# Order of coefficient rounding, coefficient products and the first tail rows in the second expert table

## What was changed

ScalarE rounds a coefficient quad ahead of the weight tile of the same step instead of behind it. VectorE multiplies the two quads of a block in steps 4 and 5 instead of 3 and 4. No tail row is added in steps 0 and 1 of the table; rows 0 and 1 are added in step 2, rows 2 and 3 in step 3, and from there one row a step as before.

```diff
@@ -1582,12 +1582,12 @@
             for B in range(N_BLOCKS):
                 for p in range(8):
                     n = E_V + 8 * B + p + 2
-                    if n < E_END:
-                        round_e(n)
                     if B < N_BLOCKS - 1 and p == 6:
                         round_c(2 * B + 2)
                     if B and p == 0:
                         round_c(2 * B + 1)
+                    if n < E_END:
+                        round_e(n)
             act.wait_ge(x_done, 3)
             norm_act(act, "final", Y, Z)
 
@@ -2127,6 +2127,12 @@
                     dve.wait_ge(y_full, 8 * seg + d + 1)
                     nc.vector.tensor_tensor(dst, dst, psum[:, d, 0:ND], ALU.add).then_inc(y_free, 1)
 
+            def tail_rows(m):
+
+                if m < 2:
+                    return range(0)
+                return range(m - 2 + min(m - 2, 2), m - 1 + min(m - 1, 2))
+
             for B in range(N_BLOCKS):
                 more = B < N_BLOCKS - 1
                 for half in range(2):
@@ -2142,9 +2148,10 @@
                             dve.wait_ge(x_moved, 48)
                         if m % 8 == 3 or m == 8 * N_BLOCKS - 1:
                             sums((m + 1) // 8)
-                        tail_add(m)
-                        if more and (m % 8 == 3 or m % 8 == 4):
-                            coefficients(2 * B + 2 + (m % 8) // 4)
+                        for k in tail_rows(m):
+                            tail_add(k)
+                        if more and (m % 8 == 4 or m % 8 == 5):
+                            coefficients(2 * B + 2 + m % 8 - 4)
             for c in range(4):
                 dst = Y[:, 4 * c:4 * c + 4, ND:NT]
                 dve.wait_ge(tail_T, c + 1)
```

## The program it belongs to

```
def peer_block(xb, w_q, sub_keys, u_tab, v_tab):
...
    gate = jax.nn.softmax(best, axis=-1)
    u = jnp.take(u_tab, eidx, axis=0)
    hid = jax.nn.gelu(jnp.einsum('nd,nhkd->nhk', xb, u.astype(xb.dtype)).astype(jnp.float32))
    coef = (gate * hid).astype(xb.dtype)
    return jnp.einsum('nhk,nhkd->nd', coef, jnp.take(v_tab, eidx, axis=0).astype(xb.dtype))
```

## The kernel as it stood

| | before |
|---|---|
| time, median of 3 runs (lowest to highest) | 5631.81 us (5627.09 to 5633.05) |
| the profiled execution's own time | 5631.95 us |
| its span | 5630.4 us |
| PE busy (share of the span) | 5447.6 us (97%) |
| DVE busy | 2964.7 us (53%) |
| ACT busy | 1533.7 us (27%) |
| first and last start of the second table's matmuls (L1197) | 4380.3 and 5584.6 us |
| PE idle there until DVE's e_lo (L1910) | 35.3 us, 21 times |
| DVE's wait for the gates of a quad (L2092) | 63.5 us, 14 times |
| DVE's wait for the first gathered row (L2118) | 17.5 us, once |

### One profiled run, no edit

The page is one execution under the profiler, slowest core; times in us unless marked ns, Lnnn a source line. Parts: engine busy times, 40 slices in busy tenths (PEclk is TensorE's granted clock), DMA queues, the critical chain, the costliest instruction groups (busy, mean ns, idle before and its releaser), DMA issues.

```text
span 5630.4 us, 78752 instructions
## 1 busy us (share of the span) xinstructions
PE 5447.6 (97%) x33527; PEld 5082.9 (90%) x33527; DVE 2964.7 (53%) x4099; ACT 1533.7 (27%) x1709; POOL 565.1 (10%) x534
## 2 busy tenths in 40 slices
PE   7999999999989999999989999999999999999998
PEld 6999988888867789998989999999999899999997
DVE  5455423223233343232349978887554566666665
ACT  4444211111122332222222234443222222222222
POOL 0000000000000000000000012222221211111110
PEclk9999999999999999999999999999999999999999
DMA  5422212221122243222233248888776777777773
GB/s 221 152 100 107 96 54 69 62 60 63 61 99 85 81 150 114 90 83 98 75 118 102 102 163 302 314 312 311 276 280 220 290 278 265 276 265 276 268 272 142
DMA packets 257490, 950.32 MB, mean 169 GB/s; under 512 B 46465, under 2 KB 130561, under 8 KB 179457
## 3 DMA queue, kind: packets, MB, share of 16 engines
q1 hardware_dynamic: 181792, 552.11, 28.5%
q0 software_dynamic: 59360, 379.63, 17.6%
q10 hardware_dynamic: 16128, 15.60, 0.8%
HBM read 855.84 MB, written 91.43 MB: 168 GB/s over the span
## 4 chain that ended last, share of the span: by engine, by line
PE 86%; DVE 8%; ACT 2%; DVEq 2%; issue 2%; DMA 1%; ACTq 0%; POOL 0%; SPq 0%; POOLq 0%; PEldq 0%
PE psum L1122 18%; PE psum L1197 18%; PE psum L845 15%; PE psum L1012 10%; PE psum L820 7%; PE psum L1029 3%; DVE e_lo L1910 2%; PE psum L796 2%; PE psum L1161 2%; PE psum L781 1%; PE psum L891 1%; PE psum L897 1%; PE psum L900 1%; DVEq L2122 1%; DMA ring<-in_v 1%
## 5 line engine op out<-in xcount | busy, mean ns | idle before, releaser
L845 PE MATMUL psum<-H,ring 128*128 128x272 f32 x3584 | 905.7, 406 | 0.7 <-ACT arena L1325 0.7
L1910 DVE TENSOR_TENSOR e_lo<-ring,e_hi 128x2048 fp32r<-128x2048 f32 x270 | 618.8, 2292 | 456.8 <-ACT e_hi L1436 441.2
L845 PEld LDWEIGHTS psum<-H,ring 128*128 128x128 f32 x3584 | 675.5, 194 | 168.1 <-issue 32.2
L1436 ACT ACTIVATE e_hi<-ring 128x2048 fp32r<-128x2048 f32 x270 | 517.4, 1916 | 927.8 <-PE psum L1197 769.9
L1197 PE MATMUL psum<-c_hi,e_hi 128*128 128x416 f32 x2048 | 721.8, 352 | 34.2 <-DVE e_lo L1910 25.0
L1197 PE MATMUL psum<-c_hi,e_lo 128*128 128x416 f32 x2048 | 723.4, 353 | 0.0
L1122 PE MATMUL psum<-h_hi,e_hi 128*128 128x416 f32 x2032 | 718.4, 354 | 4.6 <-DVE e_lo L1910 4.6
L1122 PE MATMUL psum<-h_hi,e_lo 128*128 128x416 f32 x2048 | 721.7, 352 | 0.0
L1197 PE MATMUL psum<-c_lo,e_hi 128*128 128x416 f32 x2048 | 715.6, 349 | 0.0
L1122 PE MATMUL psum<-h_lo,e_hi 128*128 128x416 f32 x2032 | 710.4, 350 | 0.0
L1197 PEld LDWEIGHTS psum<-c_hi,e_hi 128*128 128x128 f32 x2048 | 384.9, 188 | 48.5 <-issue 28.4
(11 more groups left out here) (421 smaller groups left out, 8853.8 us busy)
## 6 DMA issues: line engine op xcount, KB each, us to landing
ring<-in_weights SPq DMA_DIRECT2D x200, 1024.0 KB, 4.8
ring<-in_uT SPq DMA_DIRECT2D x128, 1024.0 KB, 5.2
ring<-in_v SPq DMA_DIRECT2D x128, 1024.0 KB, 6.8
hid<-tmp POOLq DMA_DIRECT2D x128, 208.0 KB, 6.6
gates<-arena POOLq DMA_DIRECT2D x13, 2048.0 KB, 9.7
arena<-hid SPq DMA_DIRECT2D x32, 832.0 KB, 9.7
arena<-gates SPq DMA_DIRECT2D x32, 832.0 KB, 12.7
gate_in<-arena ACTq DMA_DIRECT2D x64, 136.0 KB, 3.0
```

What stands on the lines that cost most here:

```text
L845: mm = nc.tensor.matmul(psum[:, b, 0:HN], ring[:, tile % R, k * P:(k + 1) * P], H[:, k, b * HN:(b + 1) * HN], start=(k == 0), stop=(k == K ...
L1436: nc.scalar.activation(hi_slot(n, reg), e_raw[n % R], ACT.Copy).then_inc(w_rounded, 1)
L1910: nc.vector.tensor_tensor(e_lo[n % R], e_raw[n % R], as_f32(hi_slot(n, reg)), ALU.subtract)\
```

## Timing with the edit

The kernel needs nearly the same time, 0.35% less.

The changed kernel takes 5609.97 us (median of 7 runs, 5607.75 to 5610.80), the kernel before 5630.58 us (5626.55 to 5633.05, 7 runs). The ratio is 0.9965, with a 95% interval of 0.9955 to 0.9975: faster by 20.6 us.

What follows compares the result with a forecast made beforehand. The prediction took the second table to be bound by TensorE, so only gaps between its weight tiles count. From 5631.8 us it took 21 us for the blocks and 1 us for the start: 5610 us, range 5602 to 5618.

Steps and rivals of the forecast that it cites:

- The gap in every block: Second table, once per block: TensorE waits behind a ScalarE-VectorE chain; closing it gains 1.41 us in fifteen blocks, 21 us.
- The later multiplication: Products in the second table made later: costs nothing, since VectorE waited 63.5 us for the gates there, in 14 waits.
- The start of the table: Second table's start: TensorE's 7.05 us stand mostly turns into a wait for the fifth weight tile; 1 us gained.
- The way to the slower side: Weight tiles land late every block: 2 us new wait less 1.4 gained adds 9 us, 5641 us; any slower result 0.02.

## Looking back

### Why the prediction was right

Predicted were 5610 us (5602 to 5618); measured were 5609.97 us.

**The gap in every block was seen and priced rightly, and it is the main cause.** The prediction said that before, at each block's second tile, ScalarE rounded a weight tile and then the coefficients, that VectorE split these, added a tail row and only then split the weight tile, and that this chain of 10.0 us overran a TensorE tile of 9.07 us. It counted 1.41 us in each of 15 blocks, 21 us. The traces give 1.45 us a block, 21.7 us. The 1.41 us are more than 10.0 - 9.07 because the 10.0 us are busy time alone. In the kernel before, TensorE's first matmul of one tile stood at 4697.11 us and its first behind the chain at 4707.49 us, 10.38 us later: 0.26 us until ScalarE began, and 10.12 us for the chain with its handoffs. The second matmul behind the gap came 0.10 us later than usual, which makes the 10.48 us. With ScalarE's order changed alone the kernel took 5608.4 us; with everything but ScalarE's order changed it took 5628.6 us, not to be told from the 5630.4 us of the kernel before beside it.

**The mechanism is the length of a chain across two engines.** With ScalarE untouched and only the 2.35 us tail row moved ahead of the coefficients' split, where VectorE stood waiting anyhow, the kernel took 5609.7 us, as much gained as by the change itself. VectorE had 8.26 us of idle time in that very tile before the change; it was of no use because the row stood behind the wait in the engine's order. VectorE in the kernel before:

```profile
4700.80 1.89 DVE L2097 TENSOR_TENSOR c_lo<-arena,c_hi 128x1664 fp32r<-128x1664 f32 x1 [8.26 <-ACT c_hi L1569]
4702.61 2.35 DVE L2120 SCALAR_TENSOR_TENSOR arena<-arena 128x2048 f32<-128x2048 f32 x1
```

The Trainium skill, "PSUM — Partial Sum Buffer", section "Engine vs sequencer instructions", says that ScalarE's and VectorE's queues are strictly first in, first out; the traces here agree: in the kernel before, the tail row (L2120) began at 4702.61 us, only after the split (L2097) it had nothing to do with.

The cost of a block was read from the distance between ScalarE's starts, 10.48 us over the gap against 9.07 us. That was the right measure: TensorE's idle time at that place was put down as 1.16 us for the matmul, or as 1.50 us for the weight load under "issue", and neither is the loss:

```profile
4707.49 0.45 PE L1197 MATMUL psum<-c_hi,e_hi 128*128 128x416 f32 x1 [1.16 <-DVE e_lo L1910]
```

**The later multiplication was rightly put at nothing.** VectorE's wait for the gates, 63.5 us in 14 pieces, is gone after the change, and the time does not show it. With the products left in their old steps and ScalarE's order changed, eight tiles take the same 73.3 us.

**The start of the table was right in kind, and 0.7 us too high.** The prediction said that TensorE's stand of 7.05 us behind the blocked VectorE would turn into a wait for weight tile 4 (the fifth), with 1 us left as gain. TensorE now stands 8.52 us two tiles later. The gathered rows no longer hold anything up, but the start gains 0.3 us and not 1. It is the sum of three pieces. Weight tile 4 was ready somewhat earlier after the table's first matmul (rounding began 40.3 us behind it instead of 41.6 us), as the prediction allowed, and TensorE began it 1.3 us sooner. What the prediction did not count is that the granted clock falls in the new gap, to 0.63 over its 8 us and 0.79 over the next 10 us: weight tile 4 took 11.45 us from its first matmul to the rounding that its end releases (4424.84 to 4436.29), instead of 9.45 us before (4426.65 to 4436.10), 2.0 us lost. Before, TensorE then waited for the low half of weight tile 5, and ScalarE's next start came 10.01 us later; after, it comes 9.07 us later, 0.9 us gained, because VectorE was done while TensorE was still at the slow tile. The rows of ScalarE, before and then after:

```profile
4436.10 1.92 ACT L1436 ACTIVATE e_hi<-ring 128x2048 fp32r<-128x2048 f32 x1 [8.29 <-PE psum L1197]
4446.11 1.92 ACT L1436 ACTIVATE e_hi<-ring 128x2048 fp32r<-128x2048 f32 x1 [8.10 <-PE psum L1197]
...
4436.29 1.92 ACT L1436 ACTIVATE e_hi<-ring 128x2048 fp32r<-128x2048 f32 x1 [11.76 <-PE psum L1197]
4445.36 1.92 ACT L1436 ACTIVATE e_hi<-ring 128x2048 fp32r<-128x2048 f32 x1 [7.14 <-PE psum L1197]
```

In the kernel before the clock fell as well (0.66 in the stretch around its gap), but there the loss came two tiles earlier, in front of the same transfer.

That the transfers set the time there is shown by the run with the residual's load of 4352 KB cut to 272 KB (the residual left out of the output): 5599.4 us against 5610.0 us, the gap gone, the table 10.2 us shorter. What came back is about what the wait had cost, 8.5 us of standing and 2.0 us at the lower clock. The size of the load gives no second proof of that number: by an estimate at 394 GB/s, as moved in the first 37 us of the table after the change, the 4.2 MB left out are 10.6 us, but weight tile 4 was rounded 12.7 us sooner (27.5 us after the first matmul instead of 40.3 us), and then as soon as TensorE had freed the buffer. The Trainium skill, "DMA: Bandwidth & Descriptors", section "Where 436 GB/s comes from", gives 435 GB/s as the fabric's ceiling and holds that about 358 GB/s of the memory side bind for loads. Over those 37 us the trace shows 394 GB/s and over the next 8 us 408 GB/s, nearer to the first; the measurement decides.

**The way to the slower side** was that weight tiles land late in every block. After the start no wait of ScalarE for a weight tile is left in the table, and the DMA engines' share in its middle is 0.75 to 0.79, against 0.74 to 0.77 before.

**One difference was not foreseen, and its cause stays open.** In the two profiles the part behind the table takes 47.0 us after and 45.8 us before. It lies in the 16 transposes of the tail, 3.63 us after and 1.97 us before; VectorE's additions run beside them, so the part as a whole loses 1.2 us and not 1.7. It is told below. The terms then add up: 0.5 us ahead of the table, 22.0 us in it, 1.2 us lost behind it, 21.3 us in the two spans.

### What to carry to other kernels

Where two engines in a row feed the bottleneck, write down for each tile the chain from the bottleneck's release to its next need, and compare its length with the bottleneck's tile. A piece of work in it that nobody needs soon, placed behind a wait, costs its full overrun in every round, while the engine looks half idle; here moving that piece ahead of the wait and making the input waited for one tile earlier were worth the same (5609.7 and 5608.4 us). Both together were not run; with the change or with the moved row, ScalarE's starts lie 9.07 us apart at that place, so nothing is left of this gap to gain. A stall at a phase's start that sits in front of a late transfer is hardly a gain to be had by order alone (7.05 us of standing removed here, 0.3 us gained): look when the next transfer lands before counting it.

### What the runs showed of the hardware

The granted clock in the kernel's last part differs between the profiled executions of the kernels, though the wait ahead of it is the same. Behind the last weight tile TensorE stands 2.97 us and then does 16 transposes. In the profile of the kernel before they took 1.97 us of busy time at a granted clock of 1.00:

```profile
5587.00:5589.00 2.00, 0.70 (x6) 0.71 (x7) 1.22 (x2) 0.00 (x0) 0.00 (x0) 1.00 0.00 0
5589.00:5591.00 2.00, 1.26 (x12) 1.02 (x10) 2.00 (x4) 0.00 (x0) 0.00 (x0) 1.00 0.00 0
```

In that of the changed kernel they took 3.63 us, and the clock fell to 0.50:

```profile
5564.50:5566.50 2.00, 0.66 (x4) 0.66 (x5) 1.26 (x1) 0.00 (x0) 0.00 (x0) 0.86 0.00 0
5566.50:5568.50 2.00, 2.00 (x11) 2.00 (x11) 1.38 (x2) 0.00 (x0) 0.00 (x0) 0.50 0.00 0
```

The profiled execution of the kernel before is the only one of six at 1.00. The kernel with ScalarE's order changed alone and the one with everything but that order changed have no edit in common, and in both profiles the transposes ran at the lower clock, 3.58 us and 3.69 us in the chain of waits. So no single part of the change is needed for it, and the gaps in the blocks, which the second of them still has, do not decide it. With one profiled execution of each kernel, it stays open whether chance decides or something that only the kernel before has. 0.50 is the 1.2 GHz level, 1.00 the 2.4 GHz level.
